# Recurrence of a hybrid encoder layer: projections computed a turn ahead, and a new order of TensorE and VectorE within a turn

**Profile.** One profiled execution on the slowest core, in us unless ns is written; L12 is line 12 of the kernel. 1 busy time (PEld: TensorE's weight loads), 2 busy tenths in 40 slices (PEclk: granted clock), 3 DMA queues, 4 the chain that ended last, 5 costly groups with the idle time before them and its releaser, 6 DMA issues.

```text
span 2781.9 us, 39621 instructions; the slowest of 8 cores (2764.4 to 2781.9 us)
## 1 busy us (share of the span) xinstructions
PE 2310.5 (83%) x12119; PEld 1846.7 (66%) x12119; DVE 1390.1 (50%) x2556; ACT 904.7 (33%) x1563; POOL 468.3 (17%) x764
## 2 busy tenths in 40 slices
PE   5789998878778879999348898988898999888883
PEld 4644444447767668778337787777787788777761
DVE  5446677635655354246431444444443444444458
ACT  5357777644554445433001111111111111111113
POOL 0000000002332200000002222222222222222214
PEclk9989999878777779999559999999999999999995
DMA  6110000020000223211619999999999999999963
GB/s 210 36 23 12 12 16 4 1 74 8 24 23 16 76 69 99 78 61 69 235 68 308 336 337 335 336 336 336 338 337 334 339 337 338 339 339 335 337 225 121
DMA packets 101586, 504.85 MB, mean 181 GB/s; under 512 B 13173, under 2 KB 14090, under 8 KB 66698
## 3 DMA queue, kind: packets, MB, share of 16 engines
q0 software_dynamic: 87840, 459.68, 51.7%
q1 hardware_dynamic: 13546, 42.64, 4.6%
HBM read 483.40 MB, written 16.78 MB: 180 GB/s over the span
## 4 chain that ended last, share of the span: by engine, by line
PE 56%; DMA 19%; DVE 12%; issue 6%; ACT 4%; POOL 1%; DVEq 1%; SPq 1%; PEld 0%; ACTq 0%; PEldq 0%; POOLq 0%
DMA SR<-w_gate_up 12%; PE psum L1591 10%; PE psum L373 8%; PE psum L1618 5%; PE psum L466 5%; DMA RB<-w_gate_up 5%; PE psum L1073 4%; PE psum L453 3%; PE psum L439 3%; DVE acc L1714 3%; PE psum L1604 3%; PE psum L1567 2%; PE psum L1578 1%; PE psum L222 1%; ACT SR L545 1%
## 5 line engine op out<-in xcount | busy, mean ns | idle before, releaser
L1591 PE MATMUL psum<-RB,SR 128*128 128x256 f32 x3280 | 453.0, 293 | 53.4 <-DMA SR<-w_gate_up 52.4
L1591 PEld LDWEIGHTS psum<-RB,SR 128*128 128x128 f32 x3280 | 428.1, 199 | 86.4 <-issue 80.3
L1700 DVE TENSOR_TENSOR RB<-sgt,psum 128x256 fp32r<-128x256 f32 x256 | 107.8, 421 | 648.9 <-ACT sgt L1653 620.2
L1653 ACT ACTIVATE sgt<-psum 128x256 f32<-128x256 f32 x256 | 98.8, 386 | 890.5 <-PE psum L1591 890.5
L1714 DVE TENSOR_TENSOR acc<-acc,psum 128x512 f32<-128x512 f32 x480 | 307.2, 681 | 1.3 <-PE psum L1618 1.1
L545 ACT ACTIVATE SR<-psum 128x1024 fp32r<-128x1024 f32 x256 | 259.6, 1027 | 115.1 <-PE psum L453 99.1
L1618 PE MATMUL psum<-RB 128*128 128x512 f32 x960 | 269.5, 403 | 11.4 <-DVE RB L1707 11.0
L373 PE MATMUL psum<-RA,SR 128*128 128x512 f32 x896 | 244.8, 429 | 13.9 <-DMA SR<-w_hg 8.5
L1545 POOL DMA_DIRECT2D SR<-w_down x205 | 109.1, 532 | 722.4 <-PE psum L1604 700.3
L1604 PE MATMUL psum<-SR,RB 128*128 128x512 f32 x820 | 221.0, 391 | 0.8 <-DVE RB L1700 0.8
L373 PEld LDWEIGHTS psum<-RA,SR 128*128 128x128 f32 x896 | 185.5, 211 | 54.2 <-issue 14.9
(11 more groups left out here) (275 smaller groups left out, 3426.5 us busy)
## 6 DMA issues: line engine op xcount, KB each, us to landing
SR<-w_gate_up POOLq DMA_DIRECT2D x205, 1024.0 KB
SR<-w_down POOLq DMA_DIRECT2D x205, 512.0 KB
RB<-w_gate_up POOLq DMA_DIRECT2D x51, 1024.0 KB
RB<-w_down POOLq DMA_DIRECT2D x51, 512.0 KB
x<-x SPq DMA_DIRECT2D x16, 512.0 KB, 4.8
SR<-w_hg POOLq DMA_DIRECT2D x16, 512.0 KB, 4.0
kvw<-w_kv POOLq DMA_DIRECT2D x16, 512.0 KB, 3.6
h<-wos SPq DMA_DIRECT2D x16, 512.0 KB, 2.6
```

The lines of the kernel that those rows point to most:

```text
L1591: ins = pe.matmul(ps[4 + f % 2][:, h * 256:(h + 1) * 256], wgu_b[i][:, h, j, :], xs3[ex % 2][:, j, :], start=j == 0, stop=j == 7)
```

**Old kernel.**

| | before |
|---|---|
| median of the timed runs | 2803.7 us |
| the profiled execution's own time | 2783.5 us |
| its span, slowest core (all cores 2764.4 to 2781.9) | 2781.9 us |
| TensorE matmul busy | 2310.5 us, 83% |
| VectorE busy | 1390.1 us, 50% |
| ScalarE busy | 904.7 us, 33% |
| GpSimd busy | 468.3 us, 17% |
| granted TensorE clock, mean of this core | 0.892 |

**Task.**

```python
q = heads(jax.nn.silu(u_q)); v = heads(u_i)
f = lb + (1.0 - lb) * jax.nn.sigmoid(u_f)
k, log_f = 1.0 - f, jnp.log(f)
# gla_chunkwise, chunks along the sequence
bcum = jnp.cumsum(log_f, axis=3)
q_in = q * jnp.exp(bcum)
k_in = k * jnp.exp(-bcum)
k_out = k * jnp.exp(b_last - bcum)
att = jnp.where(mask, einsum('bhnck,bhnsk->bhncs', q_in, k_in), 0.0)
o_intra = einsum('bhncs,bhnsv->bhncv', att, v)
delta = einsum('bhnck,bhncv->nbhkv', k_out, v)
# scan over chunks: S = decay * S + delta
o_inter = einsum('bhnck,nbhkv->bhncv', q_in, S_prev)
# forward and backward outputs are added, then rms_norm and a silu gate
```

**Patch.** Three things. (1) The two q pieces of every second even turn become one q piece in every even turn; the first turn keeps two. (2) TensorE issues the two f pieces of an even turn one turn earlier, in the odd turn ahead of it: one before the pairs and one after. The even turn keeps its q piece, before the pairs. ScalarE takes the pieces in its old place. (3) TensorE does transposes and scores of block k + 1 before the output of block k - 1, and VectorE adds the output of block k - 1 right after the states, no longer at the end of its turn.

```diff
@@ turn_pieces
-                if (k + 4) % 8 == 0 or (k + 2) % 8 == 0:
-                    h, b = ((k + 4) // 8, 0) if (k + 4) % 8 == 0 else ((k + 2) // 8, 2)
-                    out += [("q", h, 0, b), ("q", h, 0, b + 1)]
+                h, b = divmod(k + 6, 8)
+                if k == -4:
+                    out.append(("q", 0, 0, 0))
+                if h < 4:
+                    out.append(("q", h, 0, b // 2))
...
+        def turn_emits(k):
+            n0 = PFIRST.get(k, 0)
+            here = list(range(n0, n0 + len(turn_pieces(k))))
+            if k == -4 or k >= NB - 2:
+                return here[:1], here[1:]
+            if k % 2 == 0:
+                return here[2:], []
+            n1 = PFIRST.get(k + 1, 0)
+            ahead = list(range(n1, n1 + len(turn_pieces(k + 1)))) if k + 1 < NB - 2 else []
+            return ahead[:1], ahead[1:2]
@@ hg_pe
-                if k >= 1:
-                    out_hg_pe(pe, k - 1)
                 if 0 <= k + 1 < NB:
                     turn_k_pe(pe, k + 1)
                     scores_hg_pe(pe, k + 1)
-                mine = range(PFIRST.get(k, 0), PFIRST.get(k, 0) + len(turn_pieces(k)))
-                for n in mine[:1]:
+                if k >= 1:
+                    out_hg_pe(pe, k - 1)
+                inner, outer = turn_emits(k)
+                for n in inner:
                     piece_pe(pe, n)
                 if 0 <= k + 1 < NB:
                     pairs_pe(pe, k + 1)
-                for n in mine[1:]:
+                for n in outer:
                     piece_pe(pe, n)
@@ hg_dve
                 if 0 <= k < NB:
                     states_dve(dve, k)
+                if k >= 1:
+                    out_hg_dve(dve, k - 1)
                 if 0 <= k + 2 < NB:
                     in_dve(dve, k + 2)
                 if 0 <= k + 1 < NB:
                     mask_dve(dve, k + 1)
                 if 0 <= k + 3 < NB:
                     scan_dve(dve, k + 3)
-                if k >= 1:
-                    out_hg_dve(dve, k - 1)
```

**Forecast.** The prediction took TensorE to bound the recurrence most of the time. A pair of turns at about 16 us against 18.7 saves 2.7 us, times 15 or 16 pairs about 42 us, giving 2761 us, range 2730 to 2793.

**Outcome.** The kernel now needs 2.4% less time.

| | before | after |
|---|---|---|
| median of the timed runs | 2800.69 us | 2732.25 us |
| ratio, with its 95% interval | | 0.9757 (0.9734 to 0.9781) |
| the profiled execution's own time | 2783.5 us | 2731.97 us |
| span, slowest core | 2781.9 us | 2730.4 us |
| TensorE matmul busy | 2310.5 us | 2268.8 us |

The change took off 2.4%, 61 to 74 us by the interval. The median before holds a fourth execution, 2796.48 us, beside the three given above.

A forecast was written before the change was run, and what follows sets the result against it.

The forecast's parts named there:

- TensorE bounds the turns most of the time: In the recurrence, TensorE is busy 225.7 of 285 us, VectorE 171.8, ScalarE 147.1; TensorE idles about 59 us.
- two waits: TensorE's idle time: pairs wait 40.9 us for ScalarE's turned k, output 14.0 for VectorE's add; nearly all 55 us attacked.
- denser work should raise the clock somewhat: TensorE's mean clock in the recurrence, 0.73 against 0.93 in the dense stretch behind, should rise; no size given.
- The clock falls back in part: In the recurrence, TensorE with about 5 us of work per turn waits for VectorE; a pair takes about 16 us.
- ScalarE no longer waits for its Tanh inputs: In the recurrence, ScalarE's wait for the pieces that feed its Tanh goes away; no size given.
- VectorE needs about 6.7 us per turn with its small gaps: In the recurrence, VectorE has 5.7 us of work per turn, about 6.7 with small gaps between its instructions.
- The add taken out from behind the scan helps: On VectorE, moving the add from behind the scan attacks the output's 14.0 us wait for it.
- q_in waits for a later output: On VectorE, q_in of block k + 2 waits for an output TensorE computes behind transposes and scores; no size given.
- The strongest way to the other side: In the recurrence, output, add, q_in, mask, scores set the pace at low clock: 10 us a turn, costing 20 us, 2824.
- Chances: For the whole kernel: faster by over 2% 0.33, within 2% 0.64, slower by over 2% 0.03.

**Why the prediction was right in its direction and too small.**

**The main cause.** The time came from making the two gate pieces of every even turn in the odd turn ahead of it. Spreading the pieces and moving them ahead, with both engines' old order, shortened the recurrence stage (last matmul of the attention to last output, median of the eight cores) from 358.4 to 281.1 us, which is more than the whole change does (290.6). Spreading the q pieces without moving the gate pieces left the turns (first to last transposes, likewise) at 268.1 us against 271.5 before; so the move is what counts in the turns.

The move changed two things. First, the clock. From each odd turn of the kernel before to the start of the next turn TensorE had no piece to do. Here it ran dry twice, for 2.83 us until ScalarE had the turned k ready and for 1.99 us until VectorE had added:

```profile
800.84 1.08 PE L805 MATMUL psum<-RB,SR 128*128 128x128 f32 x4 [2.83 <-ACT SR L895]
803.91 0.45 PE L820 MATMUL psum<-SR,RB 128*128 128x128 f32 x1 [1.99 <-DVE RB L999]
```

Its windows around 786 to 808 us (length, then busy PE, PEld, DVE, ACT, POOL, clock, DMA share, GB/s):

```profile
786.60:790.10 3.50, 3.50 (x10) 2.73 (x10) 3.08 (x5) 0.00 (x0) 0.00 (x0) 0.51 0.02 5
790.60:796.20 5.60, 5.60 (x27) 4.62 (x27) 1.39 (x4) 2.78 (x4) 0.59 (x1) 1.00 0.31 88
798.00:803.90 5.90, 1.09 (x5) 0.94 (x5) 4.62 (x8) 3.27 (x9) 1.55 (x3) 0.69 0.27 83
803.90:807.80 3.90, 3.89 (x21) 3.90 (x21) 2.40 (x5) 1.85 (x4) 3.38 (x4) 0.50 0.00 0
```

After steady work the granted clock is at its upper level (1.00, 2.4 GHz). Then come 5.9 us with 1.09 us of matmuls, and the work behind them starts at 0.50, 1.2 GHz. The Trainium skill, "TensorE: Matmul & The Clock Gate", section "What's actually happening", describes just these two levels, with the slow one as the default and activity as what releases it; the trace agrees (0.50 to 0.51, and 1.00). Over the turns the clock went from 0.72 to 0.89, and the same matmuls took 177.75 us and not 215.79. That is 38.0 of the 59.5 us that the turns of the slowest core lost; the other 21.5 are less idle time. That the clock is a cause and not a companion is shown by a kernel that only adds work: with 14 gate pieces computed twice in the old kernel, the extra ones in the odd turns, the clock rose to 0.87, all matmuls but the pieces took 89.9 us and not 113.2, and the kernel took 2760 us against 2787.

Second, ScalarE's queue. Tanh of the pieces stands ahead of the exponentials of the next turn. Before, ScalarE waited 51.5 us for the first piece of its turns, and VectorE's q_in 53.7 us for the exponentials; with the pieces ready a turn early the latter is 7.1 us. What this is worth by itself no run shows. With the pieces computed twice the wait stays largely in place (41.3 us), and the turns take 243.9 us against 202.2 with the pieces truly moved; but in the windows of the slowest cores 24.6 of 37.9 us of that are the added work, and 13.3 at most are left for the wait. It is not a matter of fewer table loads: ScalarE loads a function table 29 times in the turns before (14 for Tanh, 8 for the logarithm, 7 for the exponential) and 29 times after (14, 1 and 14). The Trainium skill, "ScalarE: Activation LUTs", section "What ACT_TABLE_LOAD costs", has a load at about 1283 ns; the trace shows 1283 ns too. The same section adds some 1380 ns of draining for each switch; where the exponential's load stands in the old trace, at 796.87 us, it began 0.02 us after the Silu ahead of it ended, so the measured cost of a switch is the load alone there.

**Point by point.**

- *TensorE bounds the turns most of the time, with about 59 us idle, 40.9 and 14.0 us of it in two waits, and denser work should raise the clock somewhat.* Right as to the place and the mechanism. But the idle time was taken as the main gain, and it was the smaller part: it fell by 21.5 us only, and the pairs' wait for ScalarE merely from 40.9 to 31.8 us. The clock was worth 38.0 us.
- *The clock falls back in part, since TensorE would wait for VectorE again, so a pair of turns takes about 16 us and not 18.7; 42 us in all.* This is the step that failed, a term mis-sized: a pair took 14.0 us, 4.7 less and not 2.7 less. The clock kept 0.89 although TensorE was idle 35.8 of 213.5 us. The share of idle time does not decide it: with the reordering alone on the old kernel the share was the same, 43.4 of 258.0 us, and the clock 0.73. Where the idle time lies and what stands around it may matter, but no run varied that alone, so why the clock held stays open.
- *ScalarE no longer waits for its Tanh inputs.* Right, but it has no term in the sum. It let q_in's wait for the exponentials, the longest of VectorE, fall from 53.7 to 7.1 us.
- *VectorE needs about 6.7 us per turn with its small gaps.* Too high: with TensorE's old order put back into the changed kernel a turn takes 195.6 / 31 = 6.3 us.
- *The add taken out from behind the scan helps; q_in waits for a later output.* Both true, and the second is the larger. TensorE's new order costs: with it undone and all else kept, the kernel took 2691 to 2693 us against 2717, and the stage 273.3 us against 290.4. VectorE then waits 2.7 us for the output and not 27.3. The early add gave 7.8 us (stage 281.1 to 273.3, with the pieces moved and TensorE in its old order). The reordering on both engines alone, on the old kernel, gained 15.6 us (ratio 0.9945): there the idle gap stayed, and so did the clock, at 0.73.
- *The lead-in.* Not seen at all: spreading the q pieces takes one out from ahead of the value projections, 7.3 us.
- *The strongest way to the other side, the loop output, add, q_in, mask, scores as the pace at the low clock, 10 us a turn.* It did not come: a turn takes 210.4 / 31 = 6.8 us. Its ingredient did, as the wait for the output.
- *Chances.* Within 2% had 0.64 and faster by over 2% had 0.33; 2.4% came. The time, 2732, lies in the range of 2730 to 2793, 2 us above its lower edge, and that is partly luck: the gain from the clock was put too low and the cost of TensorE's new order had no price, and these offset each other. Without that cost the time would be about 2715 us by the stage (an estimate, 2732 less the 17.1 us between the stages of 290.4 and 273.3), below the range.

**What to carry to other kernels.**

Where TensorE alternates between dense stretches and gaps of a few microseconds, price the clock first and the gap second: move independent matmuls, even ones that are needed a turn later, into the gap, and estimate the gain as the same work at the other level plus the idle time saved. Work handed to an in-order engine should be ready before that engine comes to it, since everything queued behind it waits too: here 53.7 us of waiting on a third engine fell to 7.1. And of a change in several parts, time each with the others in place: here the order on TensorE took back 17.1 of the 85.1 us by which the rest shortens the stage (25 of 98 us of the whole time).

**What the runs showed of the hardware that was not expected.**

- Added matmuls made the kernel faster: 14 more pieces, whose results nothing reads, and 26 us less (2760 against 2787).
- The busy share of TensorE does not tell its clock. With only the order changed it was busy for 83% of the turns (214.58 of 258.0 us) at a mean clock of 0.73; with the whole change for 83% as well (177.75 of 213.5) at 0.89. The kernel before had 79% (215.79 of 273.0) and 0.72; the pieces computed twice 87% (209.98 of 242.7) and 0.87; the whole change with TensorE's old order 87% (167.96 of 192.7) and 0.93.
- A gap of much the same length can end at either level. With only the order changed TensorE worked 12 us without a pause, idled for 2.67 us, and ran the next 9.2 us at 0.50 (the first two windows below). With the whole change it was busy 10.77 of 12 us, idled for 2.56 us, and ran on at 1.00 (the last two). Why, no run here shows.

```profile
749.70:761.70 12.00, 12.00 (x56) 10.15 (x55) 5.14 (x10) 5.86 (x9) 3.85 (x6) 0.81 0.00 0
...
764.50:773.70 9.20, 9.20 (x36) 8.43 (x37) 6.89 (x13) 2.74 (x6) 3.33 (x5) 0.50 0.01 3
```

```profile
757.00:769.00 12.00, 10.77 (x71) 9.24 (x71) 9.99 (x21) 7.50 (x13) 4.64 (x7) 1.00 0.18 44
...
771.70:784.00 12.30, 10.80 (x72) 9.37 (x72) 9.68 (x21) 9.61 (x18) 6.05 (x9) 1.00 0.17 43
```
